# Transpose mode for the x1 tiles, and up and down products grouped by pairs of tiles, in a one-layer trunk on eight cores

**Profiler page.** One profiled execution on the slowest core, in us unless ns is written; L12 is line 12 of the kernel. 1 busy time (PEld: TensorE's weight loads), 2 busy tenths in 40 slices (PEclk: granted clock), 3 DMA queues, 4 the chain that ended last, 5 costly groups with the idle time before them and its releaser, 6 DMA issues.

```text
span 258.2 us, 4785 instructions; the slowest of 8 cores (257.1 to 258.2 us)
## 1 busy us (share of the span) xinstructions
PE 245.4 (95%) x1887; PEld 228.0 (88%) x1887; DVE 159.7 (62%) x348; ACT 138.6 (54%) x287; POOL 7.8 (3%) x33
## 2 busy tenths in 40 slices
PE   8899999999979799999999999999999999999991
PEld 8777889999979588899899999999999999999990
DVE  0443906899997896351443777776576566666652
ACT  3566675897796736403114455554544544453454
POOL 4000001000000002001000000000000000000000
PEclk9999999999999999999999999999999999999999
DMA  5999999977207435002999999999999999980002
GB/s 108 300 321 333 344 345 333 311 267 220 114 3 213 151 124 206 4 0 57 267 273 338 343 362 338 333 313 311 331 346 341 336 341 300 310 302 7 3 0 81
DMA packets 17534, 60.23 MB, mean 233 GB/s; under 512 B 2084, under 2 KB 2724, under 8 KB 17512
## 3 DMA queue, kind: packets, MB, share of 16 engines
q1 hardware_dynamic: 16856, 58.22, 69.5%
q0 software_dynamic: 368, 1.32, 1.9%
q10 hardware_dynamic: 288, 0.39, 0.4%
HBM read 59.40 MB, written 0.52 MB: 232 GB/s over the span
## 4 chain that ended last, share of the span: by engine, by line
PE 61%; DVE 15%; ACT 3%; issue 1%; ACTq 0%; DVEq 0%
PE ps L1396 31%; PE ps L1405 7%; PE ps L1348 6%; PE ps L1408 3%; PE ps L1079 3%; DVE kc L797 2%; PE ps L1071 2%; PE ps L1073 2%; PE ps L1072 2%; PE ps L1335 1%; DVE xt_lo L727 1%; DVE n_part L943 1%; DVE qk L807 1%; DVE kp L912 1%; DVE kp_lo L919 1%
## 5 line engine op out<-in xcount | busy, mean ns | idle before, releaser
L1396 PEld LDWEIGHTS ps<-h,raw 128*128 128x128 f32 x480 | 55.9, 190 | 1.3
L1396 PE MATMUL ps<-h,raw 128*128 128x130 f32 x480 | 56.1, 274 | 0.0
L1079 PE MATMUL ps<-xo,raw 128*128 128x130 f32 (+2 forms) x288 | 37.2, 288 | 1.5 <-ACT og L516 1.5
L1079 PEld LDWEIGHTS ps<-xo,raw 128*128 128x128 f32 x288 | 35.5, 191 | 2.6 <-ACT og L516 1.7
L1029 DVE TENSOR_TENSOR down_lo<-raw,down_hi 128x1024 fp32r<-128x1024 f32 x15 | 18.4, 1225 | 9.8 <-ACT down_hi L671 9.8
L1035 DVE SCALAR_TENSOR_TENSOR u_lift<-ps,vec,u_lift 128x128 f32<-128x128 f32 x42 | 14.7, 350 | 10.4 <-ACT u_lift L679 9.6
L679 ACT ACTIVATE u_lift<-ps,vec 128x128 f32<-128x128 f32 x21 | 9.6, 455 | 20.3 <-PE ps L1396 20.3
L1071 PE MATMUL ps<-kp_hi,xt_hi 128*128 128x256 f32 x56 | 16.7, 298 | 2.3 <-DVE kp_lo L919 2.1
L685 ACT ACTIVATE act_hi<-act_f 128x128 fp32r<-128x128 f32 x22 | 6.8, 309 | 20.2 <-DVE act_f L1043 20.2
L1396 PE MATMUL ps<-h,raw_rows 128*128 128x130 f32 x144 | 17.1, 275 | 0.0
L1396 PEld LDWEIGHTS ps<-h,raw_rows 128*128 128x128 f32 x144 | 16.7, 190 | 0.2
(11 more groups left out here) (263 smaller groups left out, 454.6 us busy)
## 6 DMA issues: line engine op xcount, KB each, us to landing
raw<-in_w_blocks SPq DMA_DIRECT2D x54, 512.0 KB, 17.8
raw<-in_w_down SPq DMA_DIRECT2D x15, 512.0 KB, 19.2
raw_rows<-in_w_blocks SPq DMA_DIRECT2D x10, 512.0 KB, 18.7
raw<-in_x_rows SPq DMA_DIRECT2D x9, 512.0 KB, 17.1
raw<-in_x_prior_t SPq DMA_DIRECT2D x8, 448.0 KB, 13.6
raw_rows<-in_w_down SPq DMA_DIRECT2D x7, 512.0 KB, 18.6
raw_x<-in_w_blocks SPq DMA_DIRECT2D x4, 512.0 KB, 18.7
raw<-in_x_own_t SPq DMA_DIRECT2D x2, 512.0 KB, 14.2
```

The costliest lines, as they stand in the source:

```text
L1079: ins = mm(dst, w_part(b, k), xo[:, k, first:], start=k == 0, stop=k == NK - 1)
L1396: ins = mm(up_bank(i, j)[:, 0:E], w_part(b, k), moving[:, k, :], start=k == 0, stop=k == NK - 1)
```

**Timings so far.**

- time, median of 3 runs: 261.69 us (lowest 261.51)
- span of the profiled execution, slowest core: 258.2 us
- spans of the eight cores: 257.1 to 258.2 us
- granted TensorE clock, mean of each core: 0.987 to 0.998
- TensorE (PE) busy: 245.4 us, 95%
- VectorE (DVE) busy: 159.7 us, 62%
- ScalarE (ACT) busy: 138.6 us, 54%

**Task.**

```python
D_MODEL, SEQ, FFN_DIM, FFN_CONV = 1024, 1024, 2816, 3

def conv_ffn(h, w_up, w_conv, b_conv, w_down):
    u = causal_dwconv(h @ w_up, w_conv, b_conv)      # width 3
    gate, up = jnp.split(u, 2, axis=-1)
    return (jax.nn.silu(gate) * up) @ w_down

def reference(x, ...):
    h = rmsnorm(x, norm1_g)
    x = x + hybrid_mixer(h, ...)                     # ends in a product with w_out
    h = rmsnorm(x, norm2_g)
    x = x + conv_ffn(h, w_up, w_ffn_conv, b_ffn_conv, w_down)
    return rmsnorm(x, final_g)
```

**Patch.** The product of each x1 tile with the identity is issued as a transpose. The feed-forward loop goes by pairs: up(i), up(i + 1), then down(i - 2), down(i - 1). After the loop down(20) follows, and the last tile's down product as before. The buffers, ScalarE's and VectorE's programs and the loads stay as they are.

```diff
@@ -1379,7 +1379,7 @@
                 pe.wait_ge(s["x1_made"], n + 1)
                 mm(bank[6 + n // 4][:, n % 4 * P:(n % 4 + 1) * P], x1[:, n, HALO:], ident[:, :], start=n % 4 == 0, stop=False,
-                   skip_group_check=True)
+                   is_transpose=True, skip_group_check=True)
@@ -1410,12 +1410,13 @@
-            for i in range(FT):
+            for i in range(0, FT, 2):
                 up(i)
-                if i >= DOWN_AFTER:
-                    down(i - DOWN_AFTER)
-            for i in range(FT - DOWN_AFTER, FT - 1):
-                down(i)
+                up(i + 1)
+                if i:
+                    down(i - 2)
+                    down(i - 1)
+            down(FT - 2)
             i = FT - 1
             pe.wait_ge(s["down_lo_made"], FT)
             pe.wait_ge(s["act_lo_made"], FT)
```

**Estimate beforehand.** It took TensorE to carry the chain without a gap from 140 us to the last up product, so only less TensorE work or the tail mattered: 261.7 + 2.4 (tail) - 0.45 (transposes) - 0.15 (pairs) = 263.5 us, range 262.0 to 265.0.

**Outcome.** The edit cost 1.0% of the run time.

The changed kernel took 263.58 us (median of 6 runs, 262.44 to 265.06) against 261.53 us for the kernel before, run beside it: a ratio of 1.0104, 95% interval 1.008 to 1.0128. The medians differ by 2.05 us, the ratio stands for about 2.7 us (2.1 to 3.3): slower by about 1%, inside the range of the prediction. The profiled execution is the slowest of the six, 265.06 us; its eight spans are 259.5 to 263.2 us. Its time is 1.86 us more than its longest span, so the 3.5 us told for the kernel before compare two different executions.

What follows compares the result with a forecast made beforehand.

Steps and rivals of the forecast that it cites:

- the range of the prediction: Whole-kernel time: 262.0 to 265.0 us around 263.5 us; within 2% was given 0.94.
- only less TensorE work or the end can move the time: From 140 us to the last up product: TensorE carries the chain without a gap, 1.38 us down and 3.59 us up per tile.
- the pairs save at most 0.2 us on TensorE: Feed-forward loop: same TensorE work, under 0.02 us lost per up/down switch, ten pairs fewer; 0.15 us entered the sum.
- 2.4 us for the end: After up(21): first square 7.2 us later, against 4.85 us before, so the tail costs 2.4 us.
- act_hi ending 5.8 us after the last up: Tail: 1.38 us down(18), 1.04 down_hi, 1.22 down_lo, then about 2.1 for convolutions, SiLU, product and act_hi.
- forecast: near 2: Tail after the last up: TensorE was to idle near 2 us there.
- the term of 0.45 us: x1 products before up(0): cheaper transposes gain about 0.35 to 0.5 us, the rest becoming a wait; 0.45 entered the sum.
- the wait for the sum of squares: Before up(0): the last x1 product stands behind the sum of squares, input ready at 142.41 us, TensorE there at 142.96.
- the wait for down(18) alone: Last tile: the split of the last down weight waits for down(18), which now comes after up(21), not before it.
- strongest way to a larger loss: Odd tiles' splits: ScalarE and VectorE exceed 9.9 us per pair by 0.4 us, giving 267.5 us; slower by over 2% 0.05.
- The sum: Whole-kernel time: 261.7 + 2.4 - 0.45 - 0.15 = 263.5 us, slower by 0.7%.
- The time it started from, 261.7 us: Time of the kernel before, 261.7 us, to which the prediction added its terms.

**Why the prediction was right, and where it missed.**

The main cause, in one sentence: with three buffers the split of the last down weight must wait for down(18), which the pairs put behind the last up product, so the whole last tile is worked off after TensorE has run dry. That costs 2.4 us at the end. Moving that one down product in the old kernel, and nothing else, makes the stage (from the end of the w_out products to the last product into `y`) 2.39 us longer (time ratio 1.0076, 1.005 to 1.0101), and a fourth buffer with the new order makes it 2.33 us shorter than in the changed kernel (time ratio to the kernel before 0.9987, 0.9966 to 1.0009).

- The prediction said that only less TensorE work or the end can move the time, since TensorE carries the chain from x1 to the last up without a gap. From the start of up(0) to the end of the last up the chain after shows the same: 103.80 us, against 105.22 us before less the 1.38 us of one moved down product. Ahead of up(0) the chain now leaves TensorE for the sum of squares (0.29 us of idle), which the prediction had too.
- It said that the pairs save at most 0.2 us on TensorE, and used 0.15. Measured over the same stretch, against the kernel with the transposes alone: 0.15 us (103.80 against 105.33 - 1.38), and 0.09 us when the pairs have four buffers. The expensive-looking alternation of up and down had cost almost nothing.
- It said 2.4 us for the end, from a sum of down(18), down_hi, down_lo and the rest of the tile, with act_hi ending 5.8 us after the last up. Measured: 249.90 to 255.73, 5.83 us, and 2.41 us in all, with TensorE idle for 2.17 us (forecast: near 2). ScalarE's table load (1.28 us) is in that end, between act_hi and the first square, before as after. The Trainium skill ("ScalarE: Activation LUTs", "What ACT_TABLE_LOAD costs") states about 1283 ns for the load itself; this trace agrees with 1.28 us.
- It missed the size of the transposes' gain, the term of 0.45 us. Measured with the transposes alone: 0.26 us in the trace. It saw the wait for the sum of squares (0.30 us of idle; the stretch to up(0) shrank by 0.37 us). What it left out is `h2`, which is made from that sum and which up(1) needs: 0.11 us of the 0.37 come from the last transpose, behind the sum-of-squares product, where they bring up(0) nearer to that product but not `h2`. The weight loads of up(1) start 1.91 us after the 16 before them, in place of 1.80 us, and the 0.11 us are gone. The time ratio, 0.9977 (0.9958 to 0.9996), confirms a small gain and can't tell 0.26 from 0.45.
- It put the loss down to the wait for down(18) alone. With the pairs kept and only the last two tiles in the old order, 0.8 us stayed against the transposes alone (114.10 against 113.31 us). The split of tile 19 had waited for down(16), behind the ups of its pair, until 240.20 us, and tiles 20 and 21 then followed without a pause at 4.24 us each. So the same wait acts one pair earlier too, through the queue on ScalarE and VectorE.
- Its strongest way to a larger loss was that these two engines would fall behind in every pair. Two tiles at 4.24 us are 8.5 us of the 9.93 us of a pair, and from up(2) to the last tile TensorE never waited for them. In the profile of the changed kernel ScalarE waited for a down product before a split ten times, 12.4 us in all, so there was slack of 1.2 to 1.4 us in every pair, and a late start did not grow.

The sum came out well (263.5 us for 263.58) partly by luck. It forecast 1.8 us more than before, and the trace shows 2.01 us more for the stage, as the transposes' gain was put 0.19 us too high. The time it started from, 261.7 us, was 0.17 us above the 261.53 us that the kernel before took beside the changed one, and this made up for most of it.

How much the whole kernel grew is known less well than the stage: the medians differ by 2.05 us, the timed ratio gives 2.7 us (2.1 to 3.3), and the mean span of all eight cores went from 258.07 us (the 25 executions of the kernel before in the experiments' ratios) to 260.39 us (the 6 of the changed kernel), by 2.3 us. The lower clock at the end, told of below, adds 0.12 us to the mean core. The longest spans of the two profiled executions differ by 5.0 us (263.2 and 258.2), and 3.05 us of that lie ahead of the changed part: core 0, the slowest after, reached the end of the w_out products at 144.45 us, against 141.40 us on the slowest core before. Its granted clock averaged 0.91 from 20 to 40 us and again from 80 to 100 us; in the kernel before no core was below 1.00 from 20 to 40 us. The eight cores after lie from 140.66 to 144.45 us at that point, and in other kernels of this study, with that part unchanged, from 139.4 to 143.2 us. Why it differs from core to core is not settled.

**What to carry to other kernels.**

When work on the busiest engine is regrouped, look not at its own switches but at what is released by each instruction that moved: here a down product also freed a buffer, and its place behind the last up delayed a preparation that had been hidden. In steady state slack absorbs such a delay, and at the end of a loop there is nothing left to hide it, so draw the last two turns separately, with each buffer's release. One more buffer bought the grouping back here (2.33 us), the old order in the last two turns only in part (1.48 us), as the turn before them was already late. But if the switches cost as little as here (under 0.02 us each) there is hardly anything to buy.

**What the runs showed of the hardware.**

A float32 product of 128 columns with the identity took two TensorE records, 0.22 us from start to start, and as a transpose it takes one, 0.11 us: half. The Trainium skill ("TensorE: Matmul & The Clock Gate", "Terms") gives the transpose mode as 4 times faster for float32; the measured factor here is 2, for a product with its weight load in a row of such pairs.

The idle time of 2.2 us before the last products is followed on some cores by a lower clock, which costs them more. The windows of core 7 of the kernel after (window, us, TensorE busy, granted clock as a share, DMA share, GB/s):

```profile
250.00:252.00 2.00, 1.65 (x8) 1.00 0.00 0
252.00:254.00 2.00, 0.18 (x1) 1.00 0.00 0
254.00:256.00 2.00, 2.00 (x6) 0.63 0.00 0
256.00:258.00 2.00, 0.14 (x1) 0.50 0.00 0
```

and TensorE's timeline of the same core:

```profile
253.82 0.47 PE L1425 MATMUL ps<-down_hi,act_hi 128*128 128x512 f32 x1 [2.17 <-DVE act_lo L1046]
254.13 0.40 PE L1426 MATMUL ps<-down_lo,act_hi 128*128 128x512 f32 x1
...
254.66 0.63 PE L1425 MATMUL ps<-down_hi,act_hi 128*128 128x512 f32 x1
255.08 0.63 PE L1426 MATMUL ps<-down_lo,act_hi 128*128 128x512 f32 x1
```

After 2.17 us of idle the granted clock fell from 2.4 to 1.2 GHz in the middle of the last six products, which then stood 0.42 us apart in place of 0.23. The last stretch was 10.64 us on this core, 10.42 and 10.28 us on two others, and 10.13 or 10.14 us on five. With down(18) alone moved it was above 10.14 us on four of eight cores, up to 11.09 us. On the other side, in the kernels with less or no idle time there (before, transposes alone, four buffers, and the old order at the end, with 0.70 us) all eight cores agree within 0.03 us. Since the slowest core sets the time, this can be paid in full where it meets the core that is last anyway. In the two profiled executions it did not: the slowest core kept its clock to the end in both (last stretch of 10.13 and 10.14 us).
